# Filling a spare expert-weight buffer ahead for its next user, with two lists at a time, another chunk order and an earlier norm

**Profiler page.** How to read it: one execution, slowest core, us unless ns; L and a number is a source line. 1 busy time by engine, 2 the same in 40 slices (tenths; PEclk the granted TensorE clock), 3 DMA queues, 4 the chain that set the end, 5 groups by cost and what they waited for, 6 DMA issues and landing times.

```text
span 1457.7 us, 21438 instructions
## 1 busy us (share of the span) xinstructions
PE 1289.8 (88%) x7908; PEld 822.3 (56%) x7908; DVE 609.1 (42%) x1507; ACT 394.9 (27%) x823; POOL 304.2 (21%) x291
## 2 busy tenths in 40 slices
PE   4879998989986999998859998999999679779986
PEld 2445577764455665555734675555564456445546
DVE  3996734563073231113530025888810732301126
ACT  4215113222040112221400123676610411112212
POOL 5001300000011233322527265000000032223330
PEclk7989999798996899999979999999999769889999
DMA  8754314236197879977495634000001637989851
GB/s 229 228 173 62 78 58 145 87 123 195 58 303 322 328 289 337 341 261 260 56 149 184 193 125 161 14 1 2 1 30 58 231 100 278 385 333 324 296 207 58
DMA packets 129535, 257.36 MB, mean 177 GB/s; under 512 B 20183, under 2 KB 102475, under 8 KB 114444
## 3 DMA queue, kind: packets, MB, share of 16 engines
q1 hardware_dynamic: 98176, 188.76, 38.0%
q0 software_dynamic: 25296, 47.18, 12.5%
q10 hardware_dynamic: 5964, 20.07, 3.4%
HBM read 319.22 MB, written 22.55 MB: 234 GB/s over the span
## 4 chain that ended last, share of the span: by engine, by line
PE 68%; DVE 13%; DMA 7%; ACT 6%; issue 4%; POOL 1%; ACTq 1%; DVEq 0%; POOLq 0%
PE bank L887 15%; PE bank L558 10%; PE bank L758 8%; PE bank L905 7%; PE bank L544 4%; DMA arena<-in_e_w_up,arena 3%; ACT arena L1462 2%; PE bank L876 2%; PE bank L1071 2%; PE bank L701 2%; PE bank L1042 2%; DMA arena<-in_n_w_in 2%; PE bank L1054 2%; PE bank L956 1%; PE bank L778 1%
## 5 line engine op out<-in xcount | busy, mean ns | idle before, releaser
L887 PE MATMUL bank<-arena 128*64 x1024 | 240.5, 395 | 24.8 <-DMA arena<-in_e_w_up,arena 18.7
L889 PE MATMUL bank<-arena 128*64 128x256 f32 x1024 | 240.5, 395 | 0.0
L887 PEld LDWEIGHTS bank<-arena 128*64 128x64 f32 x1024 | 143.6, 143 | 106.6 <-issue 38.4
L558 PE MATMUL bank<-arena 128*128 128x512 f32 x320 | 140.1, 598 | 17.2 <-DMA arena<-in_n_w_in 17.2
L889 PEld LDWEIGHTS bank<-arena 128*64 128x64 f32 x1024 | 143.6, 143 | 0.0
L2081 DVE SCALAR_TENSOR_TENSOR arena<-bank,arena 128x256 f32<-128x256 f32 x32 | 15.5, 484 | 273.0 <-ACT arena L1375 272.8
L905 PE MATMUL bank<-arena 128*64 x256 | 115.3, 593 | 4.9 <-issue 4.9
L758 PE MATMUL bank<-arena 128*128 128x512 f32 x256 | 115.6, 608 | 0.8 <-ACT arena L1331 0.8
L907 PE MATMUL bank<-arena 128*64 128x512 f32 x256 | 115.3, 593 | 0.0
L558 PEld LDWEIGHTS bank<-arena 128*128 128x128 f32 x320 | 61.0, 192 | 93.2 <-issue 75.2
L2355 POOL MEMSET arena<- 128x4096 f32 x2 | 7.0, 3508 | 388.6 <-DVEq L1494 234.6
(11 more groups left out here) (490 smaller groups left out, 2322.0 us busy)
## 6 DMA issues: line engine op xcount, KB each, us to landing
arena<-in_ada_w SPq DMA_DIRECT2D x48, 1024.0 KB, 6.0
arena<-in_e_w_gate SPq DMA_DIRECT2D x32, 1024.0 KB, 5.1
arena<-in_e_w_up SPq DMA_DIRECT2D x32, 1024.0 KB, 7.1
arena<-in_e_w_down SPq DMA_DIRECT2D x32, 1024.0 KB, 8.4
expert_rows<-arena ACTq DMA_DIRECT2D x30, 512.0 KB, 7.7
arena<-in_a_w_in SPq DMA_DIRECT2D x10, 1024.0 KB, 9.6
arena<-in_n_w_in SPq DMA_DIRECT2D x10, 1024.0 KB, 6.2
arena<-in_a_w_out SPq DMA_DIRECT2D x4, 1024.0 KB, 7.0
```

The source lines that it names most:

```text
L558: last = mm(bank(stage, i)[:, :], chunk(kind, m, c)[:, k, j * P:(j + 1) * P], hT[:, k, :], start=(k == 0), stop=(k == KD - 1))
L887: mm(b[0:HS, CC * n:CC * n + CC], xgT[:, e % 2, k, 0:HS], w2[:, CC * k:CC * k + CC], start=(k == 0), stop=(k == KD - 1), skip_group_check= ...
L889: last = mm(b[HS:P, CC * n:CC * n + CC], xgT[:, e % 2, k, HS:P], chunk(w, l, e)[:, k, :], start=(k == 0), stop=(k == KD - 1), skip_group_c ...
```

**Starting point.**

- median of 3 runs: 1460.05 us
- the profiled execution's own time: 1459.43 us
- span of its profile: 1457.7 us
- PE busy: 1289.8 us (88%)
- DVE, ACT, POOL busy: 609.1, 394.9, 304.2 us
- DMA queue of GpSimd (q0): 47.18 MB, 12.5% of 16 engines
- DMA queue of SyncE (q1): 188.76 MB, 38.0%
- chain that ended last: PE 68%, DVE 13%, DMA 7%, ACT 6%, issue 4%

**Computes.**

```python
def _hier_moe(h, wg, bg, we, be, w_gate, w_up, w_down):   # 16 experts, hidden 256, top 2 in the top group
    ...
    gate = jnp.sum(jax.nn.one_hot(expert_id, MOE_EXPERTS, dtype=f32) * w[..., None], axis=1)
    hid = jax.nn.silu(jnp.einsum('nd,edf->nef', hf, w_gate)) * jnp.einsum('nd,edf->nef', hf, w_up)
    y = jnp.einsum('nef,efd->nd', hid * gate[:, :, None].astype(hid.dtype), w_down)
    return y.reshape(B, S, D)

mod = jnp.einsum('bd,lkde->lkbe', jax.nn.silu(c), ada_w) + ada_b[:, :, None, :]
for layer in range(DEPTH):
    ...
    proj = (h @ w_in).astype(f32)          # layer 1: w_in is n_w_in, 2608 columns
    ...
    h = _modulate(x, norm_g[layer, 1], shift, scale)
    x = x + gate[:, None, :] * _hier_moe(h, ...)
return _rmsnorm(x, final_g)
```

**Patch.** Four edits. (1) `second_weights` takes, for each unit, the smallest lender index over the units e, e+2, e+4, ... (the next user of the buffer), and loads for it at unit e if e is 0 or 1 or if unit e-2 used the buffer; otherwise nothing moves. The units in which the products read a second buffer stay the same, and so does the number of loads. (2) `gathers` fetches the rows of unit 0 ahead of the first second weight. (3) The list steps come one to every second unit, instead of one to each of the first units, and the `n_w_in` chunks 4 and 5 and then 0 stand further forward in `L1_CHUNKS`. (4) The norm of a token tile behind the mixture is taken one step of the loop earlier.

```diff
 for _e in range(NI2 + 1):
-    MOE_ORDER += [("gu", 0), ("i", 0)] * (_e == 0) + [("i", _e + 1)] * (_e + 1 < PAIRS)
+    MOE_ORDER += [("gu", 0)] * (_e == 0) + [("i", _e // 2)] * (_e % 2 == 0 and _e // 2 < PAIRS)
...
-L1_CHUNKS = [("nin", 0, 4), ("ada", 3, 0), ("nin", 0, 5), ("ada", 3, 1), ("nin", 0, 0), ("ada", 3, 2), ("nin", 0, 1),
+L1_CHUNKS = [("nin", 0, 4), ("nin", 0, 5), ("ada", 3, 0), ("nin", 0, 0), ("ada", 3, 1), ("ada", 3, 2), ("nin", 0, 1),
...
-                    if 2 <= t < NT + 2:
-                        st, u = f"norm{2 * l + 2}", t - 2
+                    if 1 <= t < NT + 1:
+                        st, u = f"norm{2 * l + 2}", t - 1
...
                 def second_weights():
+                    for step in (2, 4, 8):
+                        link(V.tensor_tensor(eA[:, 0:NE - step], eA[:, 0:NE - step], eA[:, step:NE], ALU.min))
+                    link(V.tensor_scalar(fr, eA, 15.5, None, ALU.is_lt))
+                    link(V.tensor_tensor(fr[:, 2:NE], fr[:, 2:NE], extra[:, 0:NE - 2], ALU.mult))
                     link(V.tensor_scalar(eA, eA, float(P), 65536.0 + 4096.0 + l * NE * P, ALU.mult, ALU.add))
-                    link(V.scalar_tensor_tensor(out=eA, in0=extra, scalar=-65536.0, in1=eA, op0=ALU.mult, op1=ALU.add))
+                    link(V.scalar_tensor_tensor(out=eA, in0=fr, scalar=-65536.0, in1=eA, op0=ALU.mult, op1=ALU.add))
...
+                rows(0)
                 pool.wait_ge(S["xa_ready"], l + 1)
                 second("eg", 0)
-                rows(0)
                 second("eu", 0)
```

**Estimate beforehand.** TensorE was taken to set the MoE layers' pace, about 12 us a unit, except where transfers come last. The terms -15 -6 +3 -8 -3 -1 +4 = -26 us gave 1434 us, between 1416 and 1454.

**Outcome.** Faster: a run takes 0.87% less time than it did.

The changed kernel took 1447.41 us (median of 5 runs, 1445.75 to 1453.35) against 1461.03 us of the kernel before beside it: a ratio of 0.9913, 95% interval 0.989 to 0.9936, so 0.9% faster, or 12.7 us by that ratio. The profiled execution took 1445.75 us, with a span of 1444.0 us.

The account below looks back on a forecast made before the run.

Parts of the forecast that it names:

- Fills ahead in layer 1: Layer 1's mixture: loading second weights of units 4 and 5 at the start takes 15 of about 17 us of wait off.
- clock: TensorE's clock, 0.75 in the 16.2 us of work behind the first wait, gives back some 4 us there, 6 for both.
- delay at units 0 and 1: Layer 1's mixture: the early fills delay units 0 and 1, which wait for them unused, +3 us.
- Lists by twos: Mixtures: row fetches of even units and the odd units' second weights come some 4 us later, charged +4 us in all.
- The feared case: Strongest opposing case: later fetches make TensorE wait about 2.5 us in each of 14 even units, 1465 us; slower had 0.08.
- Rows of unit 0 first: Layer 0's mixture: fetching the token rows first shortens the 12.0 us row fetch, -3 us.
- Chunk order: Before layer 1's projections: the late n_w_in chunk's 17.2 us wait goes, later chunks stay tied to ada sums, -8 us.
- the sums of ada chunks: Layer 1's n_w_in loads: ring slots of summed ada chunks were said to hold up the chunk that landed after 27.6 us.
- Norm a tile earlier: Behind the mixture: taking a token tile's norm one tile earlier gives -1 us.

**Why the forecast of 1434 us was too low.**

The main cause of the outcome: the gain came from the two edits outside the mixture of experts. The chunk order and the earlier norm alone made the kernel as fast as the whole change (1445.89 us, ratio 0.9912, against 0.9913), and the mixture's edits alone gave nothing (ratio 1.0015, 0.9995 to 1.0036). In the mixture the fills ahead won 11.7 us in units 2 to 7 of layer 1 and lost 10.8 in front of them; the forecast had 21 won and 3 lost.

In what follows, a unit is one of the 16 groups of 128 rows in which a mixture runs, and its second weights are those of another expert that some units need. A fill ahead loads them several units early. A list step makes the token lists of two units, and a row fetch gathers a unit's tokens by such a list.

- **Fills ahead in layer 1: forecast -15 us of wait, -6 of clock, +3 of delay at units 0 and 1. This is the step that failed: -18 us in the sum, -0.9 measured by the profiles (-5.4 by the medians, with intervals that overlap).** The reading of who uses the buffers fits the traces: the waits lie in front of units 4 to 7, and in the kernel before GpSimd's queue moved 2.57 MB from 1160 to 1235 us and 12.46 MB from 1235 to 1310. Beside the kernel before, units 2 to 7 fell from 99.1 to 82.2 us: 12.4 us less idle time in front of products, and 3.9 us less busy time of TensorE at a granted clock of 0.98 instead of 0.88. Beside the changed kernel in which a unit loads only its own second weights, the gain is 11.7 us (93.9 to 82.2, clock 0.91 to 0.98). But the stretch from the first list step to unit 2 took 58.2 us with the fills and 47.4 without: 10.8 us lost where 3 were charged. Units 0 and 1 read no second weights, yet their products wait for the count of their parity's transfers, and the fill for unit 4 or 5 now counts there. The gap before unit 0 was 6.5 us instead of 1.8, before unit 1 4.1 instead of none. Leaving out just these waits, with the fills as they are, took 7.1 us off that stretch, left units 2 to 7 at 82.6 us, and gave 1441.73 us. So there was room for the bytes; the wait for a transfer that nobody there reads was most of the cost. Putting the first fills off to units 2 and 3 only moved it: unit 3 then waited 5.3 us, and the time was no better (1449.77 us).
- **Where the forecast erred in the sizing of the delay.** It charged 3 us because DMA was idle there (35 GB/s). But without fills only 1.8 us lie between the end of unit 0's transposes and its first product. A fill issued beside the row fetch stays hidden only if it lands within that time, and the gate and up fills of 2 MB landed later.
- **Lists by twos: forecast +4 us, for later row fetches.** The size was about right, the reason wrong. No unit after 2 waits for rows. What costs is that two list steps (1.76 us each) of every layer used to lie between units 0 and 1, where TensorE otherwise waits (6.1 us for the rows of unit 2 in the changed kernel's layer 1, 5.2 in layer 0), and now lie behind them: 98.1 us from unit 8 of layer 1 on, against 94.6 with the lists as before. With the lists put back the kernel took 1443.68 us, 3.7 less, which the intervals don't separate; the trace shows the place. The feared case, 2.5 us of wait in each even unit, did not occur: from an odd unit's first product to that of the even unit behind it, the time was 13.58 us in the later units, which is 11.82 and one list step.
- **Rows of unit 0 first: forecast -3 us in layer 0, measured +2.2.** From the first list step to unit 0 it took 24.5 to 26.0 us in the kernels with that edit, 22.5 to 22.8 in those without. The fetch took 10.1 us where it was issued first, against 12.0 behind a weight load: most of its time is not spent behind that load. The weights behind it, which unit 0 of layer 0 does read, were issued 3 to 5 us later, counted from the first list step. The Trainium skill, "DMA: Bandwidth & Descriptors", section on queues, rings and completion order, says that each DMA engine takes turns between the queues it has work for. The trace agrees as far as it goes: in those 10.1 us SyncE's queue moved 3.62 MB of own weights and GpSimd's 0.64 MB, so first in GpSimd's queue was not first in line; in layer 1, with nothing moving in SyncE's queue, the fetch issued first took 4.4 us.
- **Chunk order: forecast -8 us, measured -6.0** in the whole change, -5.2 where it and the norm were changed alone. As forecast, the chunk that had landed after 27.6 us no longer waits for a ring slot: SyncE issues it among the first, and 14 us of products run before the wait. The wait then comes at the next chunk, 9.8 us instead of 17.2. What held the slots was not the sums of ada chunks that the forecast named: the late chunk reused the slot of n_w_in chunk 4, and SyncE waited for TensorE's products from that chunk (L956). SyncE's waits from 640 to 780 us (us in total, times, longest), before and after:

```profile
SPq L445 <- PE bank L956: 58.5, 2, 52.9
```

```profile
SPq L445 <- PE bank L956: 51.7, 2, 45.2
```

In the kernel after, the next chunk stands behind two ada chunks that take the slots of n_w_in chunks 4 and 5, which come free at 732 and 739 us. SyncE's issues of the kernel after, in order of time (an issue's time includes its waiting in the queue):

```profile
676.72 10.35 SPq L445 DMA_DIRECT2D arena<-in_n_w_in  x1
732.25 7.27 SPq L445 DMA_DIRECT2D arena<-in_ada_w  x2
739.57 11.87 SPq L445 DMA_DIRECT2D arena<-in_n_w_in  x1
```

The slot is only part of that wait. The chunk issued at 739.57 us took 26.8 us to land. The likely reason, read from the trace and not tried, is GpSimd's 16 transfers of `bias_rev`, issued from 712 us on: until about 758 us they kept the DMA engines busy while little moved. From 712 to 740 us of the kernel after, at 104 GB/s (the queue's packets, MB and share of 16 engines; then issues, KB each, median us to landing):

```profile
q0 software_dynamic: 1638, 2.89, 102.2%
...
arena<-bias_rev POOLq DMA_DIRECT2D x16, 256.0 KB, 21.1
```

They are in both kernels (the chunk of the kernel before took its 27.6 us beside them), and no run moved them, so what their place costs is open.

- **Norm a tile earlier: forecast -1 us, measured -6.4 in the tail of layer 0** (-5.4 where it and the chunk order were changed alone; 36.7 to 36.9 us in the five other kernels with it, against 42.1 and 42.5 without) and -0.3 in the last tail (-1.5 where the two were changed alone). It was taken for TensorE work that moves by a few us. But VectorE takes the variance of tile t ahead of the residual of tile t+2 in both traces, so each norm that TensorE puts off holds up VectorE's next residual. VectorE's variance steps in order of time, before:

```profile
693.95 0.29 DVE L2118 TENSOR_SCALAR rstd<-bank 128x128 f32<-128x128 f32 x1 [4.03 <-PE bank L932]
...
703.12 0.29 DVE L2118 TENSOR_SCALAR rstd<-bank 128x128 f32<-128x128 f32 x1 [2.97 <-PE bank L932]
```

and after:

```profile
694.78 0.29 DVE L2123 TENSOR_SCALAR rstd<-bank 128x128 f32<-128x128 f32 x1 [0.60 <-PE bank L932]
...
701.45 0.29 DVE L2123 TENSOR_SCALAR rstd<-bank 128x128 f32<-128x128 f32 x1 [0.25 <-DVE xT L2113]
```

The waits of 4.03 and 2.97 us became 0.60 and one that is no wait for TensorE: 6.4 us, as much as that tail lost. The norm and the chunk order were not tried apart; that each has its own stage is read from the traces.

So the sum was 12.7 instead of 26 us: the mixtures gave 1.7 us by the profiles instead of 17, the norm about 6 more than forecast, the chunk order 2 less. That the total missed by 13 us and not by 19 is luck: the norm, which the forecast had nearly left out, made up a third of what the mixtures failed to give. What stays open is the exact net worth of the fills, 0.9 us by the profiles and 5.4 by the medians, and which part of the 3.7 us that stay in the first stretch with the unused waits gone is due to what: a later start of unit 0, slower products and a later row fetch were seen there, but not tried by themselves.

**What to carry to other kernels.**

A prefetch that shares a counting semaphore makes everyone who waits for that count wait for it, also those who read nothing of it (7.1 us here): look for the first wait on that count after the earlier issue, not for the user. Before moving small work out of a busy stretch, see whether it lay in a wait; there it was free. And in a tail of chained engines, ask which other engine's next steps stand behind the moved step: here 7.0 us of VectorE's waits became 0.6, which paid more than the large idea beside it. And before blaming a ring slot for a late load, see what else fills the DMA engines while it is under way.

**What the runs showed of the hardware that was not expected.**

An indirect load whose indices all lie out of bounds moves no weights, but its landing still takes time. In the kernel before, from 1310 to 1400 us, where no unit has second weights, the transfers of the second weights by issue (count, median us from issue to landing):

```profile
arena<-in_e_w_down,arena POOLq DMA_INDIRECT x8, 8.0
arena<-in_e_w_gate,arena POOLq DMA_INDIRECT x7, 6.0
arena<-in_e_w_up,arena POOLq DMA_INDIRECT x7, 5.3
```

Full, these 22 loads would be 22 MB; GpSimd's whole queue moved 1.77 MB in that stretch, token rows included. They took 5 to 8 us each beside SyncE's loads. By the program, a unit's products wait for them as for a real one; at a unit's 11.8 us that was hidden, and in that stretch TensorE has no wait in front of gate and up products. GpSimd spends about 1 us on each.
